# Making each expert's token list one expert ahead instead of two, in an encoder layer with expert-choice MoE

**Profile.** The page is one execution under the profiler, slowest core; times in us unless marked ns, Lnnn a source line. Parts: engine busy times, 40 slices in busy tenths (PEclk is TensorE's granted clock), DMA queues, the critical chain, the costliest instruction groups (busy, mean ns, idle before and its releaser), DMA issues. The chain is left out here.

```text
span 2883.1 us, 46365 instructions
## 1 busy us (share of the span) xinstructions
PE 2610.6 (91%) x17205; PEld 2317.2 (80%) x17205; DVE 1432.8 (50%) x2635; ACT 1097.9 (38%) x2050; POOL 338.5 (12%) x414
## 2 busy tenths in 40 slices
PE   7999999928899959989799919999999999999997
PEld 6887799927777738877588819999999999999997
DVE  6536600036666632225555476555555555555553
ACT  6533211115555531123333304444444444444442
POOL 2000000013333300010022120100000101000100
PEclk9999999959999979999899959999999999999999
DMA  5212111157666523210012235666666666666662
GB/s 168 84 63 71 59 53 61 45 144 202 163 146 166 130 99 117 87 59 1 9 66 83 85 102 192 210 209 209 209 209 208 209 208 207 207 207 207 207 205 73
DMA packets 295172, 392.11 MB, mean 136 GB/s; under 512 B 24144, under 2 KB 236112, under 8 KB 294992
## 3 DMA queue, kind: packets, MB, share of 16 engines
q1 hardware_dynamic: 285776, 355.96, 39.1%
q0 software_dynamic: 9216, 33.56, 4.6%
HBM read 324.19 MB, written 65.27 MB: 135 GB/s over the span
## 5 line engine op out<-in xcount | busy, mean ns | idle before, releaser
L2219 PE MATMUL moe_pg<-moe_xh,moe_guh 128*128 128x256 f32 x2048 | 581.8, 284 | 7.0 <-DVE moe_xl L2307 7.0
L2219 PE MATMUL moe_pg<-moe_xh,moe_gul 128*128 128x256 f32 x2048 | 579.5, 283 | 0.0
L2219 PE MATMUL moe_pg<-moe_xl,moe_guh 128*128 128x256 f32 x2048 | 579.4, 283 | 0.0
L2219 PEld LDWEIGHTS moe_pg<-moe_xh,moe_guh 128*128 128x128 f32 x2048 | 392.5, 192 | 16.7 <-issue 12.3
L2219 PEld LDWEIGHTS moe_pg<-moe_xl,moe_guh 128*128 128x128 f32 x2048 | 392.7, 192 | 3.2
L2219 PEld LDWEIGHTS moe_pg<-moe_xh,moe_gul 128*128 128x128 f32 x2048 | 392.6, 192 | 0.0
L2296 DVE TENSOR_TENSOR moe_gul<-lists_gu,moe_guh 128x2048 fp32r<-128x2048 f32 x128 | 293.5, 2293 | 178.2 <-ACT moe_guh L2244 178.2
L2244 ACT ACTIVATE moe_guh<-lists_gu 128x2048 fp32r<-128x2048 f32 x128 | 243.1, 1899 | 57.6 <-PEq L2177 57.6
L2266 ACT ACTIVATE moe_gs<-moe_pg 128x256 f32<-128x256 f32 x128 | 49.1, 384 | 465.5 <-PE moe_pg L2219 465.4
L2206 PE MATMUL moe_py<-moe_wdh,moe_hh 128*128 128x512 f32 x512 | 205.1, 401 | 0.0
L2206 PE MATMUL moe_py<-moe_wdl,moe_hh 128*128 128x512 f32 x512 | 200.4, 391 | 0.0
(11 more groups left out here) (391 smaller groups left out, 5376.3 us busy)
## 6 DMA issues: line engine op xcount, KB each, us to landing
lists_gu<-in_w_exp_gate SPq DMA_DIRECT2D x64, 1024.0 KB, 5.2
lists_gu<-in_w_exp_up SPq DMA_DIRECT2D x64, 1024.0 KB, 7.7
lists_wd<-in_w_exp_down SPq DMA_DIRECT2D x64, 1024.0 KB, 4.8
proj_w<-in_w_in SPq DMA_DIRECT2D x11, 1024.0 KB, 6.2
scratch_wide<-proj_wide SPq DMA_DIRECT2D x64, 128.0 KB, 1.7
mix_qk<-scratch_qkT SPq DMA_DIRECT2D x16, 512.0 KB, 4.2
mix_nm<-scratch_negM SPq DMA_DIRECT2D x32, 256.0 KB, 6.3
mix_ei<-scratch_eiT SPq DMA_DIRECT2D x32, 256.0 KB, 6.9
```

Of the source, the lines that this page charges most:

```text
L2219: mm = pe.matmul(pg[f % 2][:, q, :], w[f % RING][:, q, c, :], x[b][:, c, :], start=(c == 0 and n == 0), stop=(c == KD - 1 and n == 2))
```

**Old kernel.**

| | before |
|---|---|
| time, median of 3 runs (lowest to highest) | 2891.2 us (2887.55 to 2892.94) |
| profiled execution: time, span | 2884.76 us, 2883.1 us |
| PE busy (matmuls) | 2610.6 us, 91% |
| DVE, ACT, POOL busy | 50%, 38%, 12% |
| TensorE's granted clock, mean of the span | 0.96 |
| choose_tokens' first list begins; last sums of the last list in the loop | 1703.4 us; 2688.2 us |

**Reference program.**

```python
N_EXPERTS = 16
EXPERT_FF = 1024
CAPACITY_FACTOR = 2

def expert_choice_ffn(h, w_router, b_router, w_gate, w_up, w_down):
    B, S, _ = h.shape
    C = CAPACITY_FACTOR * S // N_EXPERTS
    logits = (h @ w_router).astype(jnp.float32) + b_router.astype(jnp.float32)
    aff = jax.nn.softmax(logits, axis=-1)
    gval, idx = lax.top_k(jnp.swapaxes(aff, 1, 2), C)
    bidx = jnp.arange(B)[:, None, None]
    xe = h[bidx, idx]
    hid = jax.nn.silu(jnp.einsum('becd,edf->becf', xe, w_gate)) * jnp.einsum('becd,edf->becf', xe, w_up)
    ye = jnp.einsum('becf,efd->becd', hid, w_down) * gval[..., None].astype(h.dtype)
    return jnp.zeros_like(h).at[bidx, idx].add(ye)
```

**Change tried.** READY goes from 2 to 1. choose_tokens makes the list of expert 0 alone, and the list of expert e + 1 is made during expert e. So the last-but-one expert makes a list too (15 lists in the loop, 14 before). The waits change with it: the gather of expert e + 1 waits for the list that is made during expert e, and the first turn for the copy of that list's sums out of the bank it shares.

```diff
 class Lists:
     PARTS = 5
-    READY = 2
+    READY = 1
@@
         def has_list(e):
-            return not isinstance(e, int)
+            return not isinstance(e, int) or e + ls.READY < EXPERTS
@@ block.gpsimd, body(e, b, last)
                 pool.wait_ge(m["turned"], e * TURNS + TURNS)
                 if not last:
-                    pool.wait_ge(m["idx_ready"], e + 1 if has_list(e) else EXPERTS - ls.READY + 1)
+                    pool.wait_ge(m["idx_ready"], e + 2)
                     p.hold(pool)
                     gather(e + 1, 1 - b)
@@ block.tensor, body(e, b, last)
                     if f == FT - TURNS and not last:
-                        pe.wait_ge(m["got_taken"], e + 1 if has_list(e) else EXPERTS - ls.READY)
+                        pe.wait_ge(m["got_taken"], e + 1)
                     if FT - TURNS <= f < FT and not last:
                         turn(e + 1, f - (FT - TURNS))
```

**After the run.** Run time went up by 4.9%.

| | before | after |
|---|---|---|
| time, median (lowest to highest) | 2892.07 us (2887.55 to 2902.82, 4 runs) | 3035.73 us (3033.48 to 3040.11, 4 runs) |
| ratio | | 1.0488, 95% interval 1.0462 to 1.0514 |
| profiled execution: time, span | 2884.76, 2883.1 us | 3040.11, 3038.4 us |
| PE busy | 2610.6 us, 91% | 2658.6 us, 87% |
| TensorE's granted clock, mean of the span | 0.96 | 0.94 |

The kernel is 144 us slower. The profiled execution is the slowest of the four; its first one-hots begin 13 us later than before (1716.84 against 1703.37), though the program is the same up to there. In one of the experiments, whose program is also that of before up to there, the first sums began 9.4 us later than before too, so this part is variation of the runs and is left out of what follows.

A forecast was written before the change was run, and what follows sets the result against it. The prediction took TensorE, busy 91% of the span, to set the expert stage's time. Its sum was 15 x (7.0 + 2.0) = 135, less 5, plus 1: +131 us, so 3022 us; it predicted 3018 us, range 2980 to 3046 us.

The forecast's parts named there:

- The saved list: Serial stretch before the experts: one list fewer is made there, 5.1 us saved once.
- The one more list in the loop: Last expert's list, now made in the loop as one more set of sums on TensorE: about 1 us.
- The wait: Inside each expert, 15 times: the first transpose of gathered rows comes 7.0 us late, behind index copy, two loads and landing.
- The clock: TensorE after every wait, 15 times: 4 us of work at half speed, 2.0 us lost each.
- the strongest way to the other side: In the loop: gather lands before TensorE reaches the transpose, only the saved list shows, 2887 us; needs a chain under 2 us.

**Why the prediction was right, and where it was off.**

The change made the kernel slower by 144 us (2892.07 to 3035.73 us, ratio 1.0488 with an interval of 1.0462 to 1.0514). The prediction was +131 us by its sum, which is 3022 us, and 3018 us as its likeliest time, in a range of 2980 to 3046 us. It gave no reason for going 4 us below its own sum; the measured time is 14 us above the sum and 18 above that choice.

**The main cause** is that the gather of the next expert's rows can no longer start early. Its index is now finished about 2 us before TensorE wants to transpose the gathered rows, and copy, two indirect loads and landing take 8.7 us. TensorE stood idle for 7.07 us in each of 15 experts, 106 us, and lost another 2.53 us behind each wait, 38 us, nearly all of it to the half-speed clock. This is shown by holding back the gather alone, in the kernel before, with all lists made as early as ever: the time was 3022.57 us, with 14 such waits. It is also shown by making the list one step sooner within the same expert, which is still only one expert ahead: no wait was left and the time was 2917.72 us.

**The saved list: right.** A serial stretch before the experts was to shrink by 5.1 us. From the first one-hots to the first index copy it went from 11.5 to 6.4 us. The one more list in the loop was taken as 1 us; its sums took 0.96 us.

**The wait: right, partly by luck.** It was taken from the only place where the chain had been exposed, copy to first transpose in 8.6 us, less what lay there already: 7.0 us, measured 7.07. The chain measured 8.66 us (2027.66 - 2019.00). But its parts differ, and that they cancel is luck. From the copy to the issue of the second load it took 2.73 us where the chain was exposed and 2.40 us in the loop; from there to the turn it took 5.89 us and 6.26 us. In the loop a 2 MB weight load, issued 4.4 us ahead of the second gather load, was draining at the same time. With that load held until the gather had landed, the landing went from 6.2 to 4.8 us at the median, the wait to 6.19 us and the time to 3022.43 us. So the weight load cost 0.9 us of each wait. The prediction feared up to 1.5 us on top of its 7.0 for this, from queues that gather and load were said to share; the profile books the two in different queues, and what both use is the DMA engines.

**The clock: right in kind, mis-sized.** 2.0 us per expert were taken, from 4 us of work at half speed; the period grew by 9.60 us, of which 2.53 us are not the wait. The 4 us were read at a single restart before the experts: TensorE had work again at 1446.75, the granted clock was 0.50 to 1450, and this is the stretch behind it:

```profile
1450.00:1454.00 4.00, 4.00 (x24) 3.64 (x24) 1.63 (x4) 0.73 (x2) 0.00 (x0) 0.91 0.00 0
```

That length isn't fixed. After the change the granted clock fell to 0.50 between 2.6 and 5.3 us into the idle time, and it was back at 1.00 from 2.8 to 6.1 us after TensorE had work again, 4.6 us in the mean, which costs 2.3 us. Filling the wait with needless products kept it at 1.00, and the 2.53 us fell to 0.17, though the gather then landed later and the kernel took only 18 us less (3017.95 us). The missing 0.5 us, 15 times, are 8 of the 14 us between the sum and the measured time, and the wait's missing 0.07 us is 1 more. The last 4 to 5 us aren't placed; they are less than the runs of the kernel before differ among themselves (2887.55 to 2902.82 us).

The Trainium skill describes this pattern in "TensorE: Matmul & The Clock Gate", section "HAM oscillation — how this bites in real kernels": a wait for a transfer that is long enough lets the clock fall, so that every tile starts at half clock, and the price is half of the time spent there. The trace agrees: the clock fell anew in each of the 15 waits, and half of the 4.6 us at half speed is 2.3 of the 2.53 us lost. In further runs, with waits of 5.1 to 7.9 us, 2.1 to 2.5 us were lost behind each, so the loss didn't grow with the wait.

**What was called the strongest way to the other side** (the gather lands in time, 2887 us) didn't come; it needed a chain of under 2 us, and it was 8.66 us.

**What to carry to other kernels.**

A value that is needed only by a chain of copies and indirect loads has its real deadline a whole chain before the instruction that uses the rows: here 8.7 us, about as long as one of the 8 steps in which the loop goes through an expert (71.28 / 8 = 8.9 us). Read the length of such a chain where it is already exposed, put it behind the moment at which the value is now ready, and count the wait once per iteration, with the half-speed stretch that follows it on TensorE. Moving the producer of the value one step forward within the iteration gave back 118 of 144 us, at the same number of iterations ahead. Moving it by 2.9 us, without looking at which engine and which load were at work at that moment, gave nothing (3042.26 us against 3035.73).

**What the runs showed of the hardware that was not expected.**

- A copy of two columns on GpSimd took 0.19 us beside an idle VectorE, and 2.0 to 2.15 us when VectorE had just begun a 2.29 us subtraction of two SBUF tensors; each time it ended 0.04 to 0.05 us after that. In the one expert where it began 0.04 us ahead of the subtraction, it took 0.18 us. The Trainium skill has this in "SBUF — State Buffer", section "SBUF: two separate sides": GpSimd and a VectorE instruction with two SBUF inputs take turns at a shared pair of ports, and whichever comes second is blocked for the whole instruction. The trace agrees: 2088.08 + 2.13 = 2090.21 us against the split's end at 2090.17 us.
- A 1 MB gather (two indirect loads) issued by GpSimd was stretched by a 2 MB weight load issued by SyncE just ahead of it. With an index that came 2.9 us sooner TensorE waited for the rows longer than without that (7.93 us against 7.07), and with the load held too, the kernel took 35 us less (3006.95 us against 3042.26). The Trainium skill says in "DMA: Bandwidth & Descriptors", section "Issuing engines are not separate DMA queues", that transfers of all issuing engines run on the same 16 DMA engines and interleave; the landings here (7.9 us with the load, 5.0 us without it) agree.
- The same 32 tiny products took 0.96 us when the last of their operands had been written 2.2 us or more ahead of them. They took 1.7 to 1.8 us when it had been written about 1 us ahead, and 2.5 us when TensorE had to wait 0.28 us for it. In one case, the last list, they took 0.96 us at 1.1 us ahead. What slows them was not isolated.
- Filling TensorE's wait with products made the awaited gather land about 1 us later. This too is open.
